# Where tiles begin inside a 16-byte line: one of two weight buffers and the hidden tiles moved by 8 bytes

## The chip, the core and the metric

The kernel runs on one core of one Trainium2 chip. The metric is device time in microseconds (us), from start to end of one execution. A core has five engines with instruction streams of their own: TensorE (PE in the profile; its weight loads are listed apart, as PEld), VectorE (DVE), ScalarE (ACT), GpSimd (POOL) and the queue that issues transfers (SP). They work on one on-chip memory of 128 partitions. An operand of an instruction is, in every partition, a start address and a pattern of elements behind it. This document is about that start address.

## The reference

A network of four mixing layers and four feed-forward parts, all in float32, on 512 tokens of width 1024 (528 in the first half, with 16 more in front). What matters here is the matrix products. A feed-forward part is

```python
def swiglu(x, w_gate, w_up, w_down):
    return (jax.nn.silu(x @ w_gate) * (x @ w_up)) @ w_down
```

with 2816 hidden columns; around these parts stand products of 1024 by 256 up to 1024 by 3072 for the mixers' inputs and outputs (attention of three kinds, two linear recurrences, a gated convolution).

## The kernel before

**Products in three passes.** TensorE reads the float32r type, which has less than float32's precision. So each operand is split into a high part (rounded) and a low part (what is left), and a product is made of three matmuls: high x high, high weights x low data, low weights x high data. In `gemm_k` (L649) these are the pairs `(wh, hi), (wh, lo), (wl, hi)`. One operand is loaded into TensorE first (LDWEIGHTS, 128 columns, 16 in a few), then the other streams through it (MATMUL, 512 columns in the form "F", 264 in "W" and "H", 256 in the "T" forms and in the seven products below). While one matmul streams, the load of the next runs.

**Weights.** `weight_plan` (L142) lists 219 blocks of up to 1024 rows by 256 columns. Block b uses buffer b % 2. For each: a transfer into `raw` (`load_block`, L473), a rounding by ScalarE into `wh` (`split_high`, L611; in the seven products `seven_high`, L519), a subtraction by GpSimd into `wl` (`split_low`, L629, its instruction is L641; `seven_low`, L532, L535), then TensorE. ScalarE may write a buffer when TensorE has finished the block before the last. Each of `wh` and `wl` has both buffers, one behind the other; one weight tile k is 256 elements.

**Data.** In the second half (from about 700 us) the input of gate and up products is NH2 and NL2 (8 tiles of 512 elements each, high and low). In the first half it is NH1 and NL1, whose tiles are 528 elements, 2112 bytes, apart. The hidden values go to GH (ScalarE, L1242) and GL (VectorE, L1284, L1614) and are read by the down products, and in the same tiles lie the inputs of the output products of the attention and the convolution of the second half. All start addresses that TensorE's matmuls of L554, L660, L664, L667 and L670 use are multiples of 32 bytes. NH2, NL2, GH, GL, `wh` and `wl` all begin at the same place of a 256-byte period.

**Gates in seven products.** From hidden column 512 on, a gate block has form "S": one two by two split product with seven instead of eight parts (`seven_pe`, L538, matmuls in L554). Its left sides are either parts of the weight tile (A11, A12, A22, and the sum S1 in the place of A21, which isn't needed) or sums in tiles of their own (`swh`, `swl`); its right sides are NH2 and NL2 or formed tiles (`thi`, `tlo`). 36 blocks have this form, 84 matmuls of 256 columns in each, 48 of which load from `wh` or `wl`.

**Order.** Gate and up blocks alternate, gates at odd b and ups at even b, in groups of up to 8 hidden tiles; behind each group stand four down blocks. TensorE runs through them in the plan's order, with results in PSUM that VectorE takes away.

The layout is written by hand, in 4-byte elements from a base:

```python
    H = at("H", 0, [P, KT, T])
    raw = at("raw", 4224, [P, 2, KT, BC])
    wh = at("wh", 8320, [P, 2, KT, BC], F32R)
    wl = at("wl", 12416, [P, 2, KT, BC], F32R)
```

## Time and profile before

| | before |
|---|---|
| median of 3 runs | 2504.3 us |
| lowest and highest run | 2500.88 and 2507.38 us |
| span of the profiled run | 2503.9 us |
| mean granted clock of TensorE | 0.995 |
| matmuls | 14279 |
| HBM read, written | 213.53 MB, 2.12 MB |

The profile is of one execution. "Span" is from its first to its last instruction. Busy time of TensorE counts a matmul from its start to the end of its last result, and the next one starts before that; the time that one matmul costs in a dense sequence is the difference of two start times. In the granted clock 1.00 is 2.4 GHz and 0.50 is 1.2 GHz. In a group of instructions, `ps<-GH,wl` says that the result goes to PSUM and that GH and wl are the operands.

### The profile page before, as it was taken

How to read it: one execution, taken by the hardware profiler on the slowest of the kernel's cores; microseconds unless marked ns; L12 is line 12 of the kernel's file. 1: busy time of each engine (PE TensorE's matmuls, PEld its weight loads, DVE VectorE, ACT ScalarE, POOL GpSimd, SP SyncE). 2: the span in 40 equal slices, each digit the busy share in tenths (PEclk: the TensorE clock that was granted, in tenths of full speed). 3: DMA queues.
4: the chain of work that ended last, by engine and by line, in shares of the span. 5: the costliest groups of instructions: out<-in, count | busy, mean ns of one | idle time of the engine just before them, and what ended most of it. 6: DMA issues, size and time to landing. Idle time of an engine off the chain costs nothing.

```text
span 2503.9 us, 35008 instructions
## 1 busy us (share of the span) xinstructions
PE 2457.6 (98%) x14279; PEld 2087.2 (83%) x14279; DVE 1211.0 (48%) x1948; ACT 1007.4 (40%) x1658; POOL 1374.0 (55%) x1010
## 2 busy tenths in 40 slices
PE   8999999999999999999999999999999999999999
PEld 7899779876678888877688988888988888888887
DVE  5666444245576242456573434462524543633333
ACT  4423444246563333437553433442423312433331
POOL 4233344421258686643167767586766454568673
PEclk9999999999999999999999999999999999999999
DMA  4223103210133333322123232323332322232322
GB/s 139 67 68 94 35 24 121 81 55 18 44 103 102 101 102 101 95 63 74 35 90 115 93 107 85 117 84 106 96 102 89 114 95 91 84 118 85 118 84 85
DMA packets 215881, 217.90 MB, mean 87 GB/s; under 512 B 10615, under 2 KB 213106, under 8 KB 215722
## 3 DMA queue, kind: packets, MB, share of 16 engines
q1 hardware_dynamic: 215520, 215.61, 27.1%
q8 instruction: 114, 1.87, 0.3%
q14 instruction: 45, 0.37, 0.0%
q10 hardware_dynamic: 202, 0.06, 0.0%
HBM read 213.53 MB, written 2.12 MB: 86 GB/s over the span
## 4 chain that ended last, share of the span: by engine, by line
PE 89%; DVE 5%; ACT 3%; POOL 1%; issue 1%; DMA 1%; SPq 0%; DVEq 0%; ACTq 0%
PE ps L667 53%; PE ps L554 14%; PE ps L660 6%; PE ps L670 5%; PE ps L664 2%; PE ps L1020 2%; ACT wh L622 1%; PE ps L1055 1%; POOL wl L641 1%; DVE tsum L599 1%; PE ps L1037 1%; PE ps L2317 1%; PE ps L2378 1%; PE ps L1818 1%; ACT bf L588 0%
## 5 line engine op out<-in xcount | busy, mean ns | idle before, releaser
L641 POOL TENSOR_TENSOR wl<-raw,wh 128x512 fp32r<-128x512 f32 (+1 forms) x650 | 863.9, 1359 | 1046.4 <-ACT wh L622 1031.7
L667 PE MATMUL ps<-NH,wh 128*128 128x512 f32 (+1 forms) x1248 | 493.3, 395 | 5.0 <-POOL wl L641 2.8
L667 PE MATMUL ps<-NL,wh 128*128 128x512 f32 (+1 forms) x1248 | 488.5, 391 | 0.0
L667 PE MATMUL ps<-NH,wl 128*128 128x512 f32 (+1 forms) x1248 | 487.6, 391 | 0.0
L622 ACT ACTIVATE wh<-raw 128x2048 fp32r<-128x2048 f32 (+5 forms) x182 | 310.6, 1707 | 430.5 <-PE ps L667 330.8
L667 PE MATMUL ps<-GH,wh 128*128 128x512 f32 x824 | 323.0, 392 | 0.0
L667 PE MATMUL ps<-GH,wl 128*128 128x512 f32 x824 | 320.7, 389 | 0.0
L667 PE MATMUL ps<-GL,wh 128*128 128x512 f32 x824 | 320.7, 389 | 0.0
L667 PEld LDWEIGHTS ps<-NH,wh 128*128 128x128 f32 (+1 forms) x1248 | 234.8, 188 | 61.0 <-issue 8.0
L667 PEld LDWEIGHTS ps<-NH,wl 128*128 128x128 f32 (+1 forms) x1248 | 234.7, 188 | 50.9
L667 PEld LDWEIGHTS ps<-NL,wh 128*128 128x128 f32 (+1 forms) x1248 | 234.8, 188 | 49.2 <-issue 1.4
L1292 DVE SCALAR_TENSOR_TENSOR H<-ps,H 128x512 f32<-128x512 f32 x96 | 66.4, 691 | 310.9 <-PE ps L667 310.8
L535 POOL TENSOR_TENSOR wl<-raw,wh 128x512 fp32r<-128x512 f32 x108 | 173.6, 1621 | 27.6 <-ACT wh L530 27.6
L667 PEld LDWEIGHTS ps<-GH,wh 128*128 128x128 f32 x824 | 154.7, 188 | 32.8 <-issue 1.0
L667 PEld LDWEIGHTS ps<-GH,wl 128*128 128x128 f32 x824 | 154.7, 188 | 32.3
L667 PEld LDWEIGHTS ps<-GL,wh 128*128 128x128 f32 x824 | 154.7, 188 | 31.4
L535 POOL TENSOR_TENSOR swl<-ssum,swh 128x512 fp32r<-128x512 f32 x108 | 154.2, 1459 | 0.0
L530 ACT ACTIVATE wh<-raw 128x512 fp32r<-128x512 f32 x108 | 63.7, 621 | 178.2 <-PE ps L667 72.0
L1284 DVE TENSOR_TENSOR GL<-tmp,GH 128x512 fp32r<-128x512 f32 x88 | 74.4, 845 | 102.2 <-ACT GH L1242 102.2
L1242 ACT ACTIVATE GH<-tmp 128x512 fp32r<-128x512 f32 x88 | 55.4, 629 | 158.8 <-DVE tmp L1282 158.7
L1282 DVE TENSOR_TENSOR tmp<-sg,tmp 128x512 f32<-128x512 f32 x88 | 88.7, 1008 | 36.3 <-ACT sg L1235 33.8
L670 PE MATMUL ps<-wh,NH 128*128 128x256 f32 (+1 forms) x320 | 90.9, 284 | 0.2 <-ACT dv L1995 0.2
(470 smaller groups left out, 5038.9 us busy)
## 6 DMA issues: line engine op xcount, KB each, us to landing
raw<-in_ffn_w_gate SPq DMA_DIRECT2D x44, 1024.0 KB, 5.3
raw<-in_ffn_w_up SPq DMA_DIRECT2D x44, 1024.0 KB, 5.3
raw<-in_ffn_w_down SPq DMA_DIRECT2D x32, 1024.0 KB, 5.1
raw<-in_w_in_ab SPq DMA_DIRECT2D x15, 1024.0 KB, 5.4
raw<-in_w_in_cd SPq DMA_DIRECT2D x14, 1024.0 KB, 5.0
raw<-in_ffn_w_down SPq DMA_DIRECT2D x16, 768.0 KB, 4.4
raw<-in_c_w_in SPq DMA_DIRECT2D x12, 1024.0 KB, 5.1
raw<-in_w_out_ab SPq DMA_DIRECT2D x8, 512.0 KB, 3.4
```

The lines of the kernel that those rows point to most:

```text
L530: nc.scalar.activation(seven_left(b, name, wh, swh), seven_full(b, name), ACT.Copy).then_inc(S("weights_high"), 1)
L535: nc.gpsimd.tensor_tensor(seven_left(b, name, wl, swl), seven_full(b, name), seven_left(b, name, wh, swh).bitcast(F32), ALU.subtract).then ...
L554: last = nc.tensor.matmul(o, seven_left(b, left, w, e)[:, k, :], seven_right(right, plain, formed)[:, k, :], start=left in ("A11", "S1", " ...
L622: nc.scalar.activation(wh[:, b % 2, 0:k, 0:w], raw[:, b % 2, 0:k, 0:w], ACT.Copy).then_inc(S("weights_high"), 1)
L641: nc.gpsimd.tensor_tensor(wl[:, b % 2, ks, 0:w], raw[:, b % 2, ks, 0:w], wh[:, b % 2, ks, 0:w].bitcast(F32), ALU.subtract).then_inc(S("wei ...
L660: last = nc.tensor.matmul(ps[0:m1 - m0, bank + h, 0:T // 2], w[:, s, k, m0:m1], x(k)[:, h * (T // 2):(h + 1) * (T // 2)], start=start, sto ...
L667: last = nc.tensor.matmul(ps[0:m1 - m0, bank, 0:SEQ], w[:, s, k, m0:m1], x(k), start=start, stop=stop)
L670: last = nc.tensor.matmul(ps[0:n_tok, bank, 0:total], x(k)[:, c0:c0 + n_tok], w[:, s, k, 0:total], start=start, stop=stop)
L1242: nc.scalar.activation(GH[:, 2 * p_ + i, :], tmp[:, i, 0:SEQ], ACT.Copy).then_inc(S("hidden_high"), 1)
L1282: nc.vector.tensor_tensor(tmp[:, i, 0:SEQ], sg[:, i, :], tmp[:, i, 0:SEQ], ALU.mult).then_inc(S("hidden"), 1)
L1284: nc.vector.tensor_tensor(GL[:, 2 * p_ + i, :], tmp[:, i, 0:SEQ], GH[:, 2 * p_ + i, :].bitcast(F32), ALU.subtract).then_inc(S("hidden_low" ...
L1292: nc.vector.scalar_tensor_tensor(out=H[:, m, META:T], in0=ps[:, bank_of(u), :], scalar=0.5, in1=H[:, m, META:T], op0=ALU.mult, op1=ALU.add ...
```

## The change

Four tiles are laid out anew. H and raw begin 32 bytes earlier. The two weight buffers are no longer two halves of wh and of wl: the even buffer (high part, then low part) begins at element 12416, the odd one at 8312 + 2. The odd one's parts so begin 8 bytes past a multiple of 16, and 24 bytes ahead of the place in the 256-byte period that they had. The even one keeps its place in that period. GH and GL become one tensor, in which GH begins 8 bytes past where it did, and GL right behind it, 8 bytes past where it did too. NH1, NL1, NH2, NL2, the sums and the formed tiles stay. All uses of `wh` and `wl` are rewritten from `wh[:, s, ...]` to `wh[s][:, ...]`; instructions, waits and transfers are the same in number and order.

```diff
-    H = at("H", 0, [P, KT, T])
-    raw = at("raw", 4224, [P, 2, KT, BC])
-    wh = at("wh", 8320, [P, 2, KT, BC], F32R)
-    wl = at("wl", 12416, [P, 2, KT, BC], F32R)
+    H = at("H", -8, [P, KT, T])
+    raw = at("raw", 4216, [P, 2, KT, BC])
+    w_even = at("w_even", 12416, [P, 2 * KT * BC], F32R)
+    w_odd = at("w_odd", 8312, [P, 2 * KT * BC + 8], F32R)
+
+    def weight_tile(base, at_):
+        return base[:, at_:at_ + KT * BC].rearrange("p (k c) -> p k c", k=KT)
+    wh = [weight_tile(w_even, 0), weight_tile(w_odd, 2)]
+    wl = [weight_tile(w_even, KT * BC), weight_tile(w_odd, 2 + KT * BC)]
...
-    GH = at("GH", GA + 40, [P, KT, SEQ], F32R)
-    GL = at("GL", GB - 88, [P, KT, SEQ], F32R)
+    hidden = at("hidden", GA + 40, [P, 2 * KT * SEQ + 8], F32R)
+    GH = hidden[:, 2:2 + KT * SEQ].rearrange("p (k c) -> p k c", k=KT)
+    GL = hidden[:, 2 + KT * SEQ:2 + 2 * KT * SEQ].rearrange("p (k c) -> p k c", k=KT)
...
-                last = nc.tensor.matmul(ps[0:m1 - m0, bank, 0:SEQ], w[:, s, k, m0:m1], x(k), start=start, stop=stop)
+                last = nc.tensor.matmul(ps[0:m1 - m0, bank, 0:SEQ], w[s][:, k, m0:m1], x(k), start=start, stop=stop)
```

## Rows read from the trace of the kernel before

**Rows 1.** Page, part 1: busy time (share of the span), instructions of each engine
```profile
PE 2457.6 (98%) x14279; PEld 2087.2 (83%) x14279; DVE 1211.0 (48%) x1948; ACT 1007.4 (40%) x1658; POOL 1374.0 (55%) x1010
```
**Rows 2.** Page, part 4: the chain that ended last, by engine and by line
```profile
PE 89%; DVE 5%; ACT 3%; POOL 1%; issue 1%; DMA 1%; SPq 0%; DVEq 0%; ACTq 0%
PE ps L667 53%; PE ps L554 14%; PE ps L660 6%; PE ps L670 5%; PE ps L664 2%; PE ps L1020 2%; ACT wh L622 1%; PE ps L1055 1%; POOL wl L641 1%; DVE tsum L599 1%; PE ps L1037 1%; PE ps L2317 1%; PE ps L2378 1%; PE ps L1818 1%; ACT bf L588 0%
```
**Rows 3.** Busy time by stretch (from:to, length, busy us and instructions, granted clock)
```profile
1290.00:1640.00 350.00, 349.71 (x1895) 304.11 (x1894) 155.40 (x199) 133.13 (x188) 247.90 (x177) 1.00 0.31 100
```
**Rows 4.** Groups of instructions: line, operands, form, count | busy us, mean ns
```profile
L667 PE MATMUL ps<-GH,wh 128*128 128x512 f32 x824 | 323.0, 392 | 0.0
L667 PE MATMUL ps<-GH,wl 128*128 128x512 f32 x824 | 320.7, 389 | 0.0
L667 PE MATMUL ps<-GL,wh 128*128 128x512 f32 x824 | 320.7, 389 | 0.0
L554 PE MATMUL ps<-thi,wh 128*128 128x256 f32 x288 | 81.6, 283 | 0.0
L554 PE MATMUL ps<-NH,wh 128*128 128x256 f32 x288 | 81.3, 282 | 0.0
```
**Rows 5.** Timeline of TensorE (start us, duration us): NH2, then GH tiles, first and last
```profile
859.69 0.39 PE L667 MATMUL ps<-NH,wh 128*128 128x512 f32 x1
...
861.73 0.39 PE L667 MATMUL ps<-NH,wh 128*128 128x512 f32 x1
...
1500.36 0.39 PE L667 MATMUL ps<-GH,wh 128*128 128x512 f32 x1
...
1511.92 0.39 PE L667 MATMUL ps<-GH,wh 128*128 128x512 f32 x1
```
**Rows 6.** The same at half clock, and that stretch's clock by stretch
```profile
17.23 0.63 PE L667 MATMUL ps<-NH,wl 128*128 128x512 f32 x1
...
19.36 0.63 PE L667 MATMUL ps<-NL,wh 128*128 128x512 f32 x1
...
17.30:19.70 2.40, 2.40 (x7) 1.91 (x6) 2.40 (x3) 2.40 (x3) 2.40 (x2) 0.50 0.00 0
```
**Rows 7.** Timeline of TensorE in a gate's seven products
```profile
868.20 0.28 PE L554 MATMUL ps<-NH,wh 128*128 128x256 f32 x1
...
869.16 0.28 PE L554 MATMUL ps<-NH,wl 128*128 128x256 f32 x1
```
**Rows 8.** Timeline of TensorE where only 16 columns are loaded
```profile
113.33 0.28 PE L670 MATMUL ps<-wh,NH 128*16 128x256 f32 x1
...
114.35 0.28 PE L670 MATMUL ps<-wh,NH 128*16 128x256 f32 x1
```
**Rows 9.** Timeline of the weight loads beside rows 5
```profile
1500.36 0.19 PEld L667 LDWEIGHTS ps<-GL,wh 128*128 128x128 f32 x1
```
**Rows 10.** Timeline of TensorE on NH1 tiles, 512 columns, a period of 12
```profile
399.04 0.40 PE L667 MATMUL ps<-NH,wh 128*128 128x512 f32 x1
399.27 0.40 PE L667 MATMUL ps<-NL,wh 128*128 128x512 f32 x1
399.51 0.40 PE L667 MATMUL ps<-NH,wl 128*128 128x512 f32 x1
...
401.82 0.40 PE L667 MATMUL ps<-NH,wh 128*128 128x512 f32 x1
```
**Rows 11.** The same with 256 columns and NH1 as the loaded operand
```profile
108.20 0.27 PE L670 MATMUL ps<-wh,NH 128*128 128x256 f32 x1
...
110.92 0.28 PE L670 MATMUL ps<-wl,NH 128*128 128x256 f32 x1
```
**Rows 12.** The same with 264 columns, in pairs, one row a pair
```profile
485.35 0.41 PE L660 MATMUL ps<-NH,wh 128*128 128x264 f32 x2
...
498.56 0.41 PE L660 MATMUL ps<-NH,wh 128*128 128x264 f32 x2
```
**Rows 13.** Timeline of DVE in the convolution: i = 0, then i = 1
```profile
1983.52 0.69 DVE L1598 TENSOR_TENSOR cu<-gcb,ps 128x512 f32<-128x512 f32 x1 [4.75 <-PE ps L667]
...
1985.48 1.54 DVE L1603 SCALAR_TENSOR_TENSOR cy<-cu,gain,cy 128x512 f32<-128x512 f32 x2
...
1989.02 0.69 DVE L1598 TENSOR_TENSOR cu<-gcb,ps 128x512 f32<-128x512 f32 x1 [1.27 <-PE ps L667]
...
1990.26 0.75 DVE L1603 SCALAR_TENSOR_TENSOR cy<-cu,gain,cy 128x512 f32<-128x512 f32 x1
```
**Rows 14.** Busy time by stretch, two periods of gate and up (POOL fifth)
```profile
865.00:886.00 21.00, 21.00 (x134) 19.11 (x133) 9.83 (x14) 6.40 (x11) 14.38 (x11) 1.00 0.33 101
886.00:907.00 21.00, 21.00 (x134) 19.11 (x133) 11.49 (x15) 9.16 (x16) 18.60 (x14) 1.00 0.32 101
```
**Rows 15.** Timeline of GpSimd in such a period ([idle before, releaser])
```profile
875.14 5.05 POOL L641 TENSOR_TENSOR wl<-raw,wh 128x512 fp32r<-128x512 f32 x4 [6.62 <-ACT wh L622]
...
882.64 1.75 POOL L535 TENSOR_TENSOR wl<-raw,wh 128x512 fp32r<-128x512 f32 x1
884.35 1.74 POOL L535 TENSOR_TENSOR wl<-ssum,wh 128x512 fp32r<-128x512 f32 x1
...
890.28 3.45 POOL L535 TENSOR_TENSOR wl<-raw,wh 128x512 fp32r<-128x512 f32 x2
896.13 1.30 POOL L641 TENSOR_TENSOR wl<-raw,wh 128x512 fp32r<-128x512 f32 x1 [2.40 <-ACT wh L622]
```

More of the change, by code:

```diff
@@ L497, in seven_left @@
             row, col = int(name[1]) - 1, int(name[2]) - 1
-            return tile[:, b % 2, QT * col:QT * col + QT, P * row:P * row + P]
-        return tile[:, b % 2, 0:QT, P:2 * P] if name == "S1" else extra[:, int(name[1]) - 2, :, :]
+            return tile[b % 2][:, QT * col:QT * col + QT, P * row:P * row + P]
+        return tile[b % 2][:, 0:QT, P:2 * P] if name == "S1" else extra[:, int(name[1]) - 2, :, :]
     def seven_right(name, plain, formed):
@@ L621, in split_high @@
         k, w = BLOCKS[b].kts, blk_cols(b)
-        nc.scalar.activation(wh[:, b % 2, 0:k, 0:w], raw[:, b % 2, 0:k, 0:w], ACT.Copy).then_inc(S("weights_high"), 1)
+        nc.scalar.activation(wh[b % 2][:, 0:k, 0:w], raw[:, b % 2, 0:k, 0:w], ACT.Copy).then_inc(S("weights_high"), 1)
     def split_first_high(act, h):
@@ L626, in split_first_high @@
         act.wait_ge(S("raw_ready_0" if h else "raw_first"), 16)
-        nc.scalar.activation(wh[:, 0, ks, :], raw[:, 0, ks, :], ACT.Copy).then_inc(S("weights_high" if h else "first_high"), 1)
+        nc.scalar.activation(wh[0][:, ks, :], raw[:, 0, ks, :], ACT.Copy).then_inc(S("weights_high" if h else "first_high"), 1)
     def split_low(pool, b):
@@ L640, in split_low @@
             ks = slice(k0, min(k, k0 + 2))
-            nc.gpsimd.tensor_tensor(wl[:, b % 2, ks, 0:w], raw[:, b % 2, ks, 0:w], wh[:, b % 2, ks, 0:w].bitcast(F32), ALU.subtract).then_inc(S("weights_low"), 1)
+            nc.gpsimd.tensor_tensor(wl[b % 2][:, ks, 0:w], raw[:, b % 2, ks, 0:w], wh[b % 2][:, ks, 0:w].bitcast(F32), ALU.subtract).then_inc(S("weights_low"), 1)
     def wait_slot(pe, u):
@@ L659, in gemm_k @@
                 for h in range(2):
-                    last = nc.tensor.matmul(ps[0:m1 - m0, bank + h, 0:T // 2], w[:, s, k, m0:m1],
+                    last = nc.tensor.matmul(ps[0:m1 - m0, bank + h, 0:T // 2], w[s][:, k, m0:m1],
                                             x(k)[:, h * (T // 2):(h + 1) * (T // 2)], start=start, stop=stop)
@@ L663, in gemm_k @@
                 m0, c0 = i // 2 * P, i % 2 * (T // 2)
-                last = nc.tensor.matmul(ps[:, bank, 0:T // 2], w[:, s, k, m0:m0 + P], x(k)[:, c0:c0 + T // 2], start=start, stop=stop)
+                last = nc.tensor.matmul(ps[:, bank, 0:T // 2], w[s][:, k, m0:m0 + P], x(k)[:, c0:c0 + T // 2], start=start, stop=stop)
             elif blk.form == "F":
                 m0, m1 = i * P, min(total, i * P + P)
-                last = nc.tensor.matmul(ps[0:m1 - m0, bank, 0:SEQ], w[:, s, k, m0:m1], x(k), start=start, stop=stop)
+                last = nc.tensor.matmul(ps[0:m1 - m0, bank, 0:SEQ], w[s][:, k, m0:m1], x(k), start=start, stop=stop)
             else:
                 c0, n_tok = token_tile(i) if blk.form == "T1" else (i * P, P)
-                last = nc.tensor.matmul(ps[0:n_tok, bank, 0:total], x(k)[:, c0:c0 + n_tok], w[:, s, k, 0:total], start=start, stop=stop)
+                last = nc.tensor.matmul(ps[0:n_tok, bank, 0:total], x(k)[:, c0:c0 + n_tok], w[s][:, k, 0:total], start=start, stop=stop)
         if k == blk.kts - 1:
@@ L688, in gemm_halves @@
                     for n, (weights, x) in enumerate(((wh, hi), (wh, lo), (wl, hi))):
-                        last = nc.tensor.matmul(o, weights[:, b % 2, k, i * P:(i + 1) * P], x(k)[:, h * w:(h + 1) * w],
+                        last = nc.tensor.matmul(o, weights[b % 2][:, k, i * P:(i + 1) * P], x(k)[:, h * w:(h + 1) * w],
                                                 start=k == 0 and n == 0, stop=k == blk.kts - 1 and n == 2)
```

## The prediction, made before the changed kernel was run
> **What bounds the kernel now.** I read the page's first part, then its chain of work, then the groups of instructions, and last the timeline of TensorE, matmul by matmul. TensorE is busy for 2457.6 of the 2503.9 us [rows 1], and of the chain that ended last 89% are matmuls, 53% those of L667 alone [rows 2]. No other engine passes 55% [rows 1]. In the 350 us from 1290 to 1640 it is busy for 349.71 [rows 3]. So the time is the number of matmuls times the step from one matmul's start to the next, and all that matters in this change is whether that step becomes another. It moves no instruction, wait or transfer: only start addresses. Busy means are of no use here (392 ns for a matmul that starts every 227 ns, [rows 4, 5]), so every number below is a difference of start times.
>
> **What a step consists of.** At half clock (granted 0.50, the level of 1.2 GHz) 512 columns take 2.13 us for 5 matmuls, 426 ns each [rows 6]: one column a cycle and nothing beside it. At full clock (1.00, 2.4 GHz) the same 512 columns would be 213.3 ns. The rows show more:
> - 512 columns of the hidden tiles GH, GL (51 matmuls in 11.56 us) and of NH2, NL2 (9 in 2.04 us): 226.7 ns, so 13.3 ns over the columns [rows 5].
> - 256 columns, full weight load (8 in 0.96 us): 120.0 ns, again 13.3 over 106.7 [rows 7].
> - 256 columns, a weight load of only 16 columns (9 in 1.02 us): 113.3 ns, 6.7 over [rows 8].
> So 6.7 ns come with every matmul at this clock, and another 6.7 ns come with the load of 128 weight columns, which starts with the matmul it runs beside (1500.36 in both lists, [rows 5, 9]). I call this second half the clash: two streams that read the same memory. That it depends on addresses the first layers show. There NH1 and NL1 have rows of 528 elements, so a tile's start, counted in steps of 256 bytes against that of the weights, is off by 0, 64, 128 or 192 bytes in turn; everywhere in [rows 5] and [rows 7] it is off by 0. The step there is 231.7 ns for 512 columns (12 matmuls in 2.78 us, [rows 10]) and 118.3 for 256 (23 in 2.72 us, [rows 11]). A start 32 bytes off also occurs: the second half of each pair of 264 columns begins 1056 bytes into a tile. 108 of these took 13.21 us, 122.3 ns each, 12.3 over their 110.0 [rows 12], with nothing in the pairs that sets the second halves apart. No row has a start that isn't a multiple of 16 bytes. The change goes where the trace has nothing, and the prediction is a choice between bounds.
>
> **Part 1, the hidden tiles 8 bytes on.** They are read by 3 x 824 = 2472 matmuls of 512 columns [rows 4] (down products, the two output products that use these tiles). From below, the most that can go is the clash: 226.7 - 220.0 = 6.67 ns each, 16.5 us. From above, they lose the common 256-byte position and go to the 231.7 ns of [rows 10]: 5.0 ns each, +12.4 us. The nearest row in distance is offset 0, with no change at all. I take the lower bound, for this reason: weights are fetched at half the pace of the moving columns (the load of 128 fills most of a step of 256), so each 16-byte line of weights falls on the beginning of a line of the moving tile when both start on a line. Eight bytes put the moving tile's line changes midway between, for both weight buffers (shifting the weights by the same 8 bytes moves them by a whole line's time of the moving stream). That no collision is left is my reading, not a row. -16.5 us.
>
> **Part 2, the odd weight buffer 8 bytes on.** By the block plan all gates of the feed-forward parts are odd, all their up products even; down products alternate. Read from the odd buffer against an unshifted tile are: the gates in seven products, 6 groups of 288 = 1728 matmuls of 256 columns [rows 4]; 816 of 512 columns (384 for the two gate blocks of each feed-forward part that aren't in seven products, 288 for the odd input blocks of the convolution, 144 for those of the latent stage); 1668 in the first half. Bounds below: 1728 x 6.67 = 11.5 us, 816 x 6.67 = 5.4 us, and for the 1668 of the first half 336 x 11.7 ns (231.7 - 220.0) and 1332 x 5.0 (118.3 - 113.3), 10 us: together -27 us. Bounds above: 816 x 5.0 = +4.1 us; the 256-column ones gain at that mean, 1728 x 1.7 = -2.9 us. By the argument above a shift of the slower stream alone keeps line on line. I take 0, and -27 and +4 for the range.
>
> **Part 3, the other engines.** ACT writes the odd high parts, GpSimd (POOL) reads them and writes the odd low parts, DVE writes GL. The nearest rows: L1598 writes cu 8 bytes past a line for i = 0 and on a line for i = 1, 0.69 us both; L1603 reads it 4 and 8 bytes past for i = 0, two in 1.54 us, and 12 bytes past for i = 1, 0.75 us [rows 13]. VectorE doesn't mind; 0 for it and, as the nearest rows there are, for ACT. GpSimd has no such row. In a period of gate and up (21 us) it is busy 14.38 and 18.60 us [rows 14], and waits 6.62 and 2.40 us for ACT before the up block [rows 15]. The odd tile's four differences take 1.75 + 1.74 + 3.45 = 6.94 us of that. They can be a third slower before the 2.40 us are gone, and this wait is the cover: 0. H and raw move by 32 bytes and stay on a line: 0.
>
> **Sum.** 2503.9 - 16.5 = 2487.4 us for a profiled run; the median of the three runs is 0.4 us above the span, so 2487.8, say 2488 us.
>
> **Rivals.**
> (a) Everything parts: what the shift does for the moving stream it does for the weights too. -16.5 - 27 = -43.5, 2461 us. For it: weight lines also change place. Against: in time they move by one line of the other stream.
> (b) Nothing happens: 2504 us, within 0.3% (7.5 us, about what a measurement can tell). For it: the dependence seen is on steps of 64 bytes, and 32 bytes off [rows 12] stays within 1 ns of the full-load value of [rows 7]. A stall of one matmul may also put both streams into step again, whatever they started with.
> The Trainium skill, "TensorE: Matmul & The Clock Gate", "Step-by-step: what each phase is for", says that TensorE has two independent read ports to SBUF and that the next load takes nothing from the running matmul. By that rule there is no clash to remove, and this rival would hold; the trace disagrees in so far as the surplus is 6.7 ns with a load of 16 columns and 13.3 with one of 128 [rows 7, 8]. The same page's "Back-to-back issue gap" has 2.5 ns over the columns for a lone matmul stream; by it 10.8 ns of the 13.3 would have another source than issue.
> (c) Slower, by one mechanism: the common 256-byte position of moving and weight tiles is itself what gives 226.7. At 512 columns 231.7 is what the rows show without it [rows 10]. Place: down and output products, and the 816. Price: (2472 + 816) x 5.0 = 16.4, less 2.9 for the seven products, +13.5: 2518 us. It decides from the point where 8 or 24 bytes count as another position. For it: it is the only dependence on addresses that the trace does show. Against: these were offsets of 64 bytes and more, and the 264-column halves 32 bytes off show no price.
> (d) GpSimd is slower at starts off 16 bytes. If its four odd differences took twice as long, 6.9 - 2.4 to 6.6 us per gate would show, 0.3 to 4.5 us, x 36 gates: up to 160 us. Chance 0.03.
>
> **Chances.** The forecast (moving stream parts from the weights) 0.28, (a) or something between it and the forecast 0.14, (b) 0.25, (c) 0.30, (d) 0.03. Faster by over 0.3% is 0.42, within 0.3% 0.25, slower 0.33. The range: below 2464 only a full (a), 0.06 left out; above, (c) with some matmuls at 236 instead of 232 ns (single gaps in [rows 10] reach 240) would add another 8 us, 2526; beyond it 0.10. Range 2464 to 2526. As both signs hold much of the chance, the forecast's own range stands beside it: 2480 to 2496, 8 us each way for terms that I took at 0 (a third of part 2's 27 us, half of part 1).
>
> **What would show it.** In the timeline of TensorE: matmuls on GH and GL start every 220 ns (forecast), 227 (b) or 232 (c), in even and odd down blocks alike; if the even ones gain and the odd ones don't, it is the difference between the two starts that counts and not the place of the moving one, and part 1 is worth half, 8 us. The gates' seven products with the odd tile stay at 120.0 (forecast) or go to 113.3 (a); up products, which read nothing that is shifted, stay at 226.7 in every case. L641 and L535 keep 1.3 and 1.75 us, else (d). The prediction is wrong if the streams fall into step on their own, or if a line begun in its middle costs the moving stream a fetch that it can't hide.

## The result, and the profile after the change

The changed kernel takes 2518.61 us (median of 4 runs, 2514.73 to 2521.42), the kernel before, run beside it, 2505.16 us (4 runs). The ratio is 1.0058, 95% interval 1.0044 to 1.0072: slower by 0.6%, 11 to 18 us. The forecast was 2488 us and faster. The span of the profiled run is 2519.6 us, 15.7 more than before, at the same mean granted clock (0.995). In the changed file every line of the old one from L495 on stands 6 lines further down (L667 is L673, L554 is L560, L641 is L647, L535 is L541).

Page of the kernel after, parts 1 and 4 (answering [rows 1, 2]):
```profile
PE 2476.9 (98%) x14279; PEld 2097.9 (83%) x14279; DVE 1173.3 (47%) x1948; ACT 1008.0 (40%) x1658; POOL 1282.9 (51%) x1010
...
PE 93%; DVE 3%; ACT 2%; POOL 1%; issue 1%; DMA 0%; SPq 0%; DVEq 0%; ACTq 0%
```
TensorE is busy for 19.3 us more with the same 14279 matmuls, its share of the chain goes from 89% to 93%. And two engines that the prediction left as they were have become quicker: GpSimd is busy for 91 us less, VectorE for 38 us less.

Timeline of TensorE after the change (start us, us from the first start to the last end, operands, count): a down block with odd weights, then one with even weights, then the first and the last of 48 matmuls of an odd gate block and of the first and last of 48 of the up block behind it. These answer [rows 5]:
```profile
1350.01 11.36 PE L673 MATMUL ps<-hidden,w_odd 128*128 128x512 f32 x48
...
1361.21 11.36 PE L673 MATMUL ps<-hidden,w_even 128*128 128x512 f32 x48
...
1286.19 0.40 PE L673 MATMUL ps<-NH,w_odd 128*128 128x512 f32 x1
...
1297.06 0.39 PE L673 MATMUL ps<-NH,w_odd 128*128 128x512 f32 x1
...
1297.29 0.39 PE L673 MATMUL ps<-NH,w_even 128*128 128x512 f32 x1
...
1307.97 0.40 PE L673 MATMUL ps<-NH,w_even 128*128 128x512 f32 x1
```
A matmul of 512 columns is shown 0.40 us long, so 48 of them take (11.36 - 0.40) / 47 = 0.2332 us from start to start. (Taken over all starts in the trace it is 233.33 ns.) Before, it was 226.67, so the change is +6.67 ns, in even and odd down blocks alike. The odd gate block is at 10.87 / 47 = 231.2 ns (before 226.7). The up block, which reads nothing that was shifted, is at 10.68 / 47 = 227.2, as in its like before (1313.83 to 1324.51, also 10.68).

Seven products after the change, first and last of 84 matmuls of 256 columns, answering [rows 7]:
```profile
1308.20 0.28 PE L560 MATMUL ps<-NH,w_odd 128*128 128x256 f32 x1
...
1318.08 0.28 PE L560 MATMUL ps<-thi,w_odd 128*128 128x256 f32 x1
```
9.88 / 83 = 119.0 ns, 0.9 less than the 119.9 before. (The mean over all such blocks of a part is 119.2.)

So the gain forecast for part 1 has the opposite sign, and part 2 has a small price and a small gain. Summed over starts, the second feed-forward part (ffn1; the four are ffn0 to ffn3), from its first matmul to its last, splits up as in this table. The first feed-forward part, ffn0, and the latent stage stand ahead of it, the convolution behind ffn2. The gates' column has two small matmuls in it that stand between the gates. The first 709 us aren't used: they vary by 7 us between the profiled runs of these kernels (704.0 to 711.1), while the later feed-forward parts of one kernel agree within 0.3 us.

| ffn1, us | gates, 96 x 512 col. | ups, 528 x 512 | seven products, 756 x 256 | downs, 527 x 512 | whole part |
|---|---|---|---|---|---|
| before | 23.03 | 120.53 | 90.66 | 119.45 | 353.7 |
| after | 23.13 | 120.04 | 90.15 | 122.97 | 356.3 |
| hidden tiles alone | 22.87 | 120.49 | 90.63 | 122.70 | 356.7 |
| odd buffer alone | 23.13 | 120.04 | 89.94 | 120.82 | 353.9 |

The 0.49 us that the ups lost are not shorter steps. Before, the first up block has one wait in it. TensorE before, in that up block:
```profile
1296.12 0.39 PE L667 MATMUL ps<-NH,wl 128*128 128x512 f32 x1
1296.80 0.50 PE L667 MATMUL ps<-NH,wh 128*128 128x512 f32 x1 [0.29 <-POOL wl L641]
```
The starts lie 0.68 and then 0.34 us apart instead of 0.23, 0.56 us lost to GpSimd's low part. After the change no such gap is left. The timelines of GpSimd and VectorE some 15 to 20 us earlier, where the odd buffer's low parts are made, before (L641, L599) and then after (L647, L605), show what led there:
```profile
1272.76 7.02 POOL L641 TENSOR_TENSOR wl<-raw,wh 128x512 fp32r<-128x512 f32 x4 [5.40 <-ACT wh L622]
...
1278.56 3.57 DVE L599 TENSOR_TENSOR tsum<-bf,tsum 128x1024 f32<-128x1024 f32 x2
```
```profile
1277.54 5.23 POOL L647 TENSOR_TENSOR w_odd<-raw,w_odd 128x512 fp32r<-128x512 f32 x4 [5.72 <-ACT w_odd L628]
...
1283.77 2.47 DVE L605 TENSOR_TENSOR tsum<-bf,tsum 128x1024 f32<-128x1024 f32 x2
```
Four differences into the odd buffer take 5.23 us instead of 7.02. Of VectorE's four sums there, the first two take 3.90 instead of 3.47 us and the last two 2.47 instead of 3.57, 0.67 us less together. Against the start of the part, VectorE's next operation, then ACT's rounding, then GpSimd's next low parts come some 0.57 us earlier for it, as much as the wait was long. The wait is gone in both kernels that have the odd buffer shifted, and is there with the hidden tiles alone.

ffn0 begins while low parts are late in any case, and gains more: its longest steps go from 1.40 to 0.55 us (at the end of a gate) and from 2.28 to 1.60 us (seven products). With the smaller ones some 1.9 us of waiting are gone there.

The sum for the whole kernel is then: hidden tiles 2472 x 6.67 = +16.5 us; 816 matmuls of 512 columns with the odd buffer x 4.5 = +3.7; seven products 3024 x -0.67 = -2.0; waits, -1.9 in ffn0 and 3 x -0.56; ups 2112 x 0.14 = +0.3. Together +14.9. Between the starts of the first and last matmul of each part the trace has +1.6 (ffn0), +2.4 (latent stage), +2.6, +2.8 and +2.8 (the other three), +2.6 (convolution): +14.8 us, and +0.9 in the first 709 us, 15.7 in the spans.

### The profile page after: what moved, and what is told of

It reads as the page before. It is cut to its first block, busy times and chain, and to the rows that moved or that the text cites. A ratio compares the mean times of both kernels' runs of the same rounds, so it can differ in the third digit from the quotient of the medians.

```text
span 2519.6 us, 35008 instructions
## 1 busy us (share of the span) xinstructions
PE 2476.9 (98%) x14279; PEld 2097.9 (83%) x14279; DVE 1173.3 (47%) x1948; ACT 1008.0 (40%) x1658; POOL 1282.9 (51%) x1010
## 4 chain that ended last, share of the span: by engine, by line
PE 93%; DVE 3%; ACT 2%; POOL 1%; issue 1%; DMA 0%; SPq 0%; DVEq 0%; ACTq 0%
PE ps L673 57%; PE ps L560 14%; PE ps L666 6%; PE ps L676 5%; PE ps L670 2%; PE ps L1026 2%; PE ps L1061 1%; PE ps L1043 1%; PE ps L2323 1%; PE ps L1824 1%; PE ps L2384 1%; PE ps L695 0%; POOL w_odd L541 0%; POOL swl L541 0%; PE ps L2189 0%
## 5 line engine op out<-in xcount | busy, mean ns | idle before, releaser
L647 POOL TENSOR_TENSOR w_even<-raw,w_even 128x512 fp32r<-128x512 f32 (+2 forms) x398 | 517.2, 1331 | 686.0 <-ACT w_even L628 672.3
L673 PE MATMUL ps<-NH,w_even 128*128 128x512 f32 x1792 | 565.3, 391 | 3.2 <-DVE NL L783 1.9
L647 POOL TENSOR_TENSOR w_odd<-raw,w_odd 128x512 fp32r<-128x512 f32 x252 | 286.6, 1166 | 464.4 <-ACT w_odd L628 463.2
L673 PEld LDWEIGHTS ps<-NH,w_even 128*128 128x128 f32 x1792 | 335.1, 187 | 79.1 <-issue 5.3
L673 PE MATMUL ps<-NL,w_even 128*128 128x512 f32 (+1 forms) x896 | 349.7, 390 | 0.0
L673 PE MATMUL ps<-hidden,w_even 128*128 128x512 f32 x1248 | 298.7, 397 | 0.0
L673 PE MATMUL ps<-hidden,w_odd 128*128 128x512 f32 x1224 | 292.6, 397 | 0.0
L673 PEld LDWEIGHTS ps<-hidden,w_even 128*128 128x128 f32 x1248 | 238.5, 192 | 52.1 <-issue 0.5
L673 PEld LDWEIGHTS ps<-hidden,w_odd 128*128 128x128 f32 x1224 | 233.8, 192 | 50.7 <-issue 0.5
L673 PE MATMUL ps<-NH,w_odd 128*128 128x512 f32 x704 | 230.0, 400 | 0.0
L673 PEld LDWEIGHTS ps<-NL,w_even 128*128 128x128 f32 (+1 forms) x896 | 167.7, 187 | 34.5 <-issue 0.2
L541 POOL TENSOR_TENSOR w_odd<-raw,w_odd 128x512 fp32r<-128x512 f32 x108 | 152.2, 1422 | 30.3 <-ACT w_odd L536 30.3
L673 PEld LDWEIGHTS ps<-NH,w_odd 128*128 128x128 f32 x704 | 133.4, 189 | 32.2 <-issue 1.9
L541 POOL TENSOR_TENSOR swl<-ssum,swh 128x512 fp32r<-128x512 f32 x108 | 152.3, 1438 | 0.0
L673 PE MATMUL ps<-NL,w_odd 128*128 128x512 f32 x352 | 139.5, 396 | 0.0
L560 PE MATMUL ps<-thi,w_odd 128*128 128x256 f32 x576 | 114.5, 281 | 0.0
```

Of the source, the lines that this page charges most:

```text
L541: nc.gpsimd.tensor_tensor(seven_left(b, name, wl, swl), seven_full(b, name), seven_left(b, name, wh, swh).bitcast(F32), ALU.subtract).then ...
L560: last = nc.tensor.matmul(o, seven_left(b, left, w, e)[:, k, :], seven_right(right, plain, formed)[:, k, :], start=left in ("A11", "S1", " ...
L647: nc.gpsimd.tensor_tensor(wl[b % 2][:, ks, 0:w], raw[:, b % 2, ks, 0:w], wh[b % 2][:, ks, 0:w].bitcast(F32), ALU.subtract).then_inc(S("wei ...
L673: last = nc.tensor.matmul(ps[0:m1 - m0, bank, 0:SEQ], w[s][:, k, m0:m1], x(k), start=start, stop=stop)
```

## The experiments

**Hidden tiles alone.** The kernel before, with GH and GL 8 bytes on (`mla` is the latent stage; `tiles` takes a base and a shift in elements of 4 bytes).
```diff
-    GH = at("GH", GA + 40, [P, KT, SEQ], F32R)
-    GL = at("GL", GB - 88, [P, KT, SEQ], F32R)
+    hidden = at("hidden", GA + 40, [P, 2 * KT * SEQ + 128], F32R)
+    G_SHIFT = {'ffn0': (2, 2), 'ffn1': (2, 2), 'ffn2': (2, 2), 'ffn3': (2, 2), 'mla': (2, 2), 'conv': (2, 2)}
+    GH = {n: tiles(hidden, a) for n, (a, _) in G_SHIFT.items()}
+    GL = {n: tiles(hidden, KT * SEQ + b) for n, (_, b) in G_SHIFT.items()}
```


> GH and GL begin 8 bytes later, everything else as before. Both theories below put the price of the change mostly here. Period theory: only the difference of the two starts within 256 bytes counts, so down products go from 226.7 to some 232 to 233.3 ns; 2472 x 6.6 = +16 us. Line theory: a moving tile that begins in the middle of a 16-byte line costs the same. A third one, that the weights' shift is what slows the down products, expects 0.

Measured: 2519.38 us against 2505.5, ratio 1.0059 [1.0036, 1.0083]. First and last of 48 matmuls of a down block with even weights:
```profile
1355.17 0.40 PE L675 MATMUL ps<-hidden,wh 128*128 128x512 f32 x1
...
1366.11 0.39 PE L675 MATMUL ps<-hidden,wl 128*128 128x512 f32 x1
```
10.94 / 47 = 232.8 ns, in odd blocks the same; gates, ups and seven products as before, the wait of 0.29 us too. This edit alone costs what the whole change costs.

**Odd weight buffer alone.** The changed kernel, with the hidden tiles back in their old place.
```diff
-    GH = hidden[:, 2:2 + KT * SEQ].rearrange("p (k c) -> p k c", k=KT)
-    GL = hidden[:, 2 + KT * SEQ:2 + 2 * KT * SEQ].rearrange("p (k c) -> p k c", k=KT)
+    GH = hidden[:, 0:KT * SEQ].rearrange("p (k c) -> p k c", k=KT)
+    GL = hidden[:, KT * SEQ:2 * KT * SEQ].rearrange("p (k c) -> p k c", k=KT)
```


> The change without the shift of GH and GL: the odd weight buffer 8 bytes past a line, H and raw 32 bytes earlier. Period theory: odd down blocks and odd gate blocks of 512 columns leave 226.7 for 231 to 233, even ones stay; some 1236 + 816 matmuls x 4 to 6.6 ns less 2 us of the seven products, +7 to +12 us. Line theory with the moving side at fault: 0 for the down products. GpSimd's odd differences stay at 1.09 us in both.

Measured: 2505.77 us against 2505.5, ratio 1.0006 [0.9995, 1.0017]. Down blocks with odd and with even weights:
```profile
1346.98 11.26 PE L673 MATMUL ps<-hidden,w_odd 128*128 128x512 f32 x48
...
1358.08 11.07 PE L673 MATMUL ps<-hidden,w_even 128*128 128x512 f32 x48
```
Odd 10.87 / 47 = 231.2 ns, even 10.68 / 47 = 227.2. So the 1224 matmuls that read hidden tiles with odd weights and the 816 cost 4.5 ns each, 9.2 us, and almost nothing of it is left in the time. The table shows where it goes: in ffn1 downs +1.4, gates +0.1, but seven products -0.7 (118.97 ns) and the ups -0.5 (their wait), together +0.3 us. By parts the starts show -0.8 us in ffn0 (its longer waits shrink as above), +0.3, +0.5 and +0.4 in the other three, +0.4 in the latent stage, +1.8 in the convolution: +2.6 us, inside the interval of the ratio (-1.3 to +4.3 us). So this half of the change pays in steps and gets it back in seven products and waits. The 7 to 12 us that were expected of it didn't come, since the expectation had no such waits in it. In the whole change the hidden tiles' own +6.67 takes the place of that +4.5.

**Scans of the distance.** Every part of the model has its own copies of GH, GL, NH2 and NL2, so one kernel can hold a different shift in each of the four feed-forward parts (weights stay at multiples of 256 bytes). Three kernels were run so, each once: 2523.96, 2529.20 and 2530.34 us, against 2504 to 2506 before. In the diffs shifts are in elements of 4 bytes:
```diff
+    X_SHIFT = {'ffn0': (2, 2), 'ffn1': (4, 4), 'ffn2': (8, 8), 'ffn3': (16, 16), 'mla': (0, 0), 'conv': (0, 0)}
+    G_SHIFT = {'ffn0': (4, 4), 'ffn1': (8, 8), 'ffn2': (16, 16), 'ffn3': (32, 32), 'mla': (0, 0), 'conv': (0, 0)}
```


> Weights as before. In the four feed-forward parts GH and GL begin 16, 32, 64 and 128 bytes later, NH2 and NL2 8, 16, 32 and 64 bytes. Period theory: every one of these leaves 226.7 ns (up products, down products) for 231 to 234. Line theory: all but the 8 bytes of NH2 in the first part stay at 226.7.

> As scan_a, with GH and GL 4, 8, 192 and 248 bytes later and NH2 and NL2 128, 192, 248 and 256. Period theory: 233 everywhere but in the last part's up products (256 bytes, the same place again): 226.7. Line theory: 226.7 at 128, 192 and 256, more at 4, 8 and 248.

> More points of the curve, weights as before: GH and GL 48, 96, 160 and 224 bytes later, NH2 and NL2 160, 176, 208 and 224. Period theory: none of these under 226.7 ns at 512 columns (64 bytes gave 229, the others 231 to 238); in the seven products the 192 bytes that gave 114.6 instead of 119.7 ns have neighbours in between, 115 to 118.

Mean steps of 512-column matmuls, waits left out, some 520 of them for each value (hidden tiles in down blocks; plain tiles, NH2 and NL2, in up blocks):

| bytes past a multiple of 256 | 0 | 4 | 8 | 16 | 32 | 48 | 64 | 96 | 128 | 160 | 176 | 192 | 208 | 224 | 248 | 256 |
|---|---|---|---|---|---|---|---|---|---|---|---|---|---|---|---|---|
| hidden tiles, ns | 226.7 | 238.0 | 233.3 | 231.7 | 233.3 | 233.3 | 228.9 | 233.3 | 232.4 | 234.2 | | 233.3 | | 233.4 | 232.2 | |
| plain tiles, ns | 227.2 | | 233.3 | 231.8 | 233.4 | | 232.6 | | 232.5 | 234.1 | 231.5 | 233.5 | 234.6 | 233.3 | 231.7 | 227.3 |

The two ends in the timeline, hidden tiles at 4 bytes, then plain tiles at 256:
```profile
814.93 0.40 PE L675 MATMUL ps<-hidden,wh 128*128 128x512 f32 x1
...
826.12 0.40 PE L675 MATMUL ps<-hidden,wl 128*128 128x512 f32 x1
...
2173.70 0.39 PE L675 MATMUL ps<-x2h,wh 128*128 128x512 f32 x1
...
2184.36 0.39 PE L675 MATMUL ps<-x2h,wl 128*128 128x512 f32 x1
```
11.19 / 47 = 238.0 and 10.66 / 47 = 226.7 ns (226.7 in this block, which stands first; 227.3 over all). None of the 14 distances tried between 0 and 256 bytes is as good as 0; 8 bytes isn't special, 32 bytes costs as much. The period of 256 bytes, which [rows 10] only hinted at, is there.

The plain and the hidden row differ at 64 bytes by 3.7 ns. The plain value there is a mean of two levels, in up blocks whose places are all the same. Scan_a's first up block of ffn3, then one behind some seven products:
```profile
2166.20 0.39 PE L675 MATMUL ps<-x2h,wh 128*128 128x512 f32 x1
...
2176.96 0.39 PE L675 MATMUL ps<-x2h,wl 128*128 128x512 f32 x1
...
2209.49 0.40 PE L675 MATMUL ps<-x2h,wh 128*128 128x512 f32 x1
...
2220.46 0.40 PE L675 MATMUL ps<-x2h,wl 128*128 128x512 f32 x1
```
10.76 / 47 = 229.0 and 10.97 / 47 = 233.4 ns; the last nine of the part's eleven up blocks stand at 233.4. So the distance alone doesn't set the step: one set of places can run at two steps, and something other than the block's own places counts too. What it is no run shows. One product kind went the other way: 256-column products with a plain tile 192 bytes on stand at 114.6 ns instead of 119.7.

**Everything 8 bytes past a line, differences zero.** Both weight buffers, the plain tiles and the hidden tiles are all moved back by 24 bytes (`X_SHIFT`, too, is 2 elements in every part).
```diff
+    w_all = at("w_all", 8312, [P, 4 * KT * BC + 8], F32R)
+    wh = [weight_tile(2 + i * KT * BC) for i in (0, 1)]
+    wl = [weight_tile(2 + (2 + i) * KT * BC) for i in (0, 1)]
+    x2h = at("x2h", XA - 8, [P, KT * SEQ + 128], F32R)
+    x2l = at("x2l", XB - 8, [P, KT * SEQ + 128], F32R)
...
+    hidden = at("hidden", GA + 32, [P, 2 * KT * SEQ + 128], F32R)
+    G_SHIFT = {'ffn0': (2, 2), 'ffn1': (2, 2), 'ffn2': (2, 2), 'ffn3': (2, 2), 'mla': (2, 2), 'conv': (2, 2)}
```


> Both weight buffers, NH2, NL2, GH and GL begin 8 bytes past a 16-byte line, all 24 bytes ahead of where they were, so that their differences within 256 bytes are 0 again. Period theory: down products, up products and the convolution's inputs at 226.7 ns as before. Line theory: 233, as in the change. For GpSimd both buffers' differences should take 1.09 instead of 1.29 us, if it is the off-line start that made the odd ones faster.

Measured, in one run: 2532.15 us, span 2530.4. A down block (with one matmul of the block ahead of it) and all low parts of GpSimd at L653 (ns least/median/most):
```profile
1361.59 11.59 PE L679 MATMUL ps<-hidden,w_all 128*128 128x512 f32 x49
```
```profile
L653 POOL TENSOR_TENSOR w_all<-raw,w_all x650: 637/1095/2084, 15.1 to 2508.4; 128x512 fp32r<-128x512 f32 x161, 128x336 fp32r<-128x336 f32 x1, 128x320 fp32r<-128x320 f32 x1
```
(11.59 - 0.40) / 48 = 233.1 ns; ups stand at the same step, gates at 232.0 to 233.2. With a difference of zero the step is not 226.7, so the 256-byte difference isn't all: the common place has a price of its own. GpSimd is quick in both buffers now.

**Common shifts on a line.** Odd weights, plain and hidden tiles moved together by 16 bytes in ffn0, 32 in ffn1, 64 in ffn2, 192 in ffn3. Even weights stay.
```diff
+    def w_shift(b):
+        part = [n for n, v in sorted(FIRST.items(), key=lambda x: x[1]) if v <= b][-1]
+        return {"ffn0": 4, "ffn1": 8, "ffn2": 16, "ffn3": 48}.get(part, 0) if b % 2 else 0
```


> In each feed-forward part the odd weight buffer, NH2, NL2, GH and GL are moved together, onto a 16-byte line again: by 16 bytes in ffn0, 32 in ffn1, 64 in ffn2, 192 in ffn3; the even buffer stays at a multiple of 256 bytes. Odd gate and odd down blocks then have a difference of 0 on a line; even up and even down blocks have the moving tile off by that many bytes. Theory A (what counts is the difference of the two starts, and beside it whether they lie on a 16-byte line): odd 512-column blocks at 226.7 ns in all four parts, even ones at the values of the scans before (231.7, 233.3, 229 to 232, 233). Theory B (each stream's own place within 256 bytes counts): odd blocks above 226.7 too, 229 to 234. Seven products on the shifted plain tiles: 120.0 by A in all parts; by B another value, lowest (114 to 118) where both are 192 bytes on. Total: A +7 us, B +14 us against before.

Odd down blocks with everything 16 and then 32 bytes on, then the even down block behind the latter (tile 32 bytes on, weights at 0):
```profile
798.95 11.35 PE L690 MATMUL ps<-hidden,w_odd 128*128 128x512 f32 x48
...
1345.29 11.05 PE L690 MATMUL ps<-hidden,w_odd 128*128 128x512 f32 x48
...
1356.18 11.35 PE L690 MATMUL ps<-hidden,w_even 128*128 128x512 f32 x48
```
233.1, 226.7 and 233.3 ns; at 64 and 192 bytes together 226.9 and 227.4. So a common shift is nearly free at 32, 64 and 192 bytes, and not at 16 (nor at -24, above). For 512 columns theory A held but for its line: what fits these five shifts is a granule of 32 bytes, not of 16. Of the places tried, 226.7 to 227.6 ns came only where both conditions held: a difference of a multiple of 256 bytes, and both starts at a multiple of 32. For the seven products A's 120.0 came in no part: they stand at 118.2, 118.9, 118.3 and 118.0 ns, nearer to B, which had its lowest value in the last. (Their formed tiles and sums' weights hadn't moved.) The one run took 2511.72 us, 11.7 more than the one run of the kernel before beside it, between A's 7 and B's 14.

**Is there a clash with the weight load?** In the down blocks one in three, and then all but the first and last of a unit, load 16 weight columns instead of 128. The first kernel leaves out most of the low-weight term of its down products and the second seven eighths of their rows, so both are for measuring alone. First the line of the kernel with one in three, then that of the other:
```diff
+                if n == 2 and k < blk.kts - 1 and "down" in blk.weight[0]:
+                    m1 = m0 + 16
...
+                if not start and not stop and "down" in blk.weight[0]:
+                    m1 = m0 + 16
```


> Weights as before; GH and GL shifted by 8 bytes in ffn0, 0 in ffn1, 4 in ffn2, 16 in ffn3. In every down block the third product of a contraction step (low weights) loads and uses 16 weight columns instead of 128 (so the down products leave out most of the low-weight term, and the output is not the reference's). A matmul that runs beside the 16-column load shows what the moving tile's start costs with almost no weight load beside it. Theory A (the surplus is a clash with the weight load): those steps are 220.0 ns in all four parts, while the others keep 233.3, 226.7, 238 and 231.7. Theory B (a tile that begins off a line costs the moving stream fetches of its own): they are 220.0 at shift 0 and 16 bytes, and 226 to 232 at 4 and 8 bytes.

> Weights as before; GH and GL shifted by 0 bytes in ffn0, 8 in ffn1, 4 in ffn2, 32 in ffn3. In every down unit all products but the first and the last of its 24 or more load and use 16 weight columns instead of 128 (the down products leave out seven eighths of their result's rows, so the output is not the reference's). Here almost no weight load is left beside the moving stream, in a regular sequence. Theory A (the surplus over 213.3 ns is 6.7 ns per matmul and a clash with the weight load on top): 220.0 ns in all four parts. Theory B (a tile that begins off a line costs the moving stream fetches of its own, clash or no clash): 220 at 0 and 32 bytes, 226 to 232 at 8 and 4 bytes. Total: by A about 9 to 30 us less than before.

With one in three, in one run: 2519.82 us; down blocks at 231.5 ns with shift 0, 231.2 at 16 bytes, 233.2 (odd) and 235.7 (even) at 8, 237.8 at 4. The steps beside the short load itself are 231.3 at shift 0 and 228.0 at 16 bytes. With all, in one run: 2510.99 us, where the kernel before took 2508.31 beside it; 9 to 30 us less had been expected. Its timeline: a down block of ffn0 (shift 0); a load and the first and last matmul of a block in ffn1 (shift 8 bytes); first and last matmul of a block in ffn3 (shift 32 bytes):
```profile
807.38 0.40 PE L677 MATMUL ps<-hidden,wh 128*128 128x512 f32 x1
...
818.20 0.39 PE L677 MATMUL ps<-hidden,wl 128*128 128x512 f32 x1
...
1352.19 0.10 PEld L677 LDWEIGHTS ps<-hidden,wh 128*16 128x16 f32 x1
...
1352.18 0.39 PE L677 MATMUL ps<-hidden,wh 128*128 128x512 f32 x1
...
1363.06 0.40 PE L677 MATMUL ps<-hidden,wl 128*128 128x512 f32 x1
...
2243.23 0.39 PE L677 MATMUL ps<-hidden,wh 128*128 128x512 f32 x1
...
2254.00 0.39 PE L677 MATMUL ps<-hidden,wl 128*128 128x512 f32 x1
```
The load is 0.10 us long (0.19 in [rows 9]), and the steps are 10.82 / 47 = 230.2, 10.88 / 47 = 231.5 and 10.77 / 47 = 229.1 ns. Means over the parts, beside those with full loads:

| bytes past a multiple of 256 | 0 | 4 | 8 | 32 |
|---|---|---|---|---|
| full loads, ns | 226.7 | 238.0 | 233.3 | 233.3 |
| short loads, ns | 231.0 | 237.5 | 232.5 | 229.3 |

No step came to 220; no single one in these blocks is under 224. That settles one thing: the 226.7 with full loads isn't a floor plus a clash that goes when the load goes, since with seven eighths of the loading gone the matmuls at equal places became slower, by 4.3 ns. Both theories are out with it, as both had 220 at shift 0. But the price of a shift isn't the moving stream's alone either. Among short loads 8 bytes cost 1.5 ns more than shift 0, where among full loads they cost 6.7; 32 bytes are quicker than shift 0 by 1.7, where they cost 6.7; 4 bytes keep 6.5 of their 11.3. So most of what the change cost belongs to what full loads at equal places give (226.7) and a shifted tile loses. Why that sequence is quicker than one with short loads stays open.

**Can the places be used for a gain?** The scans' 114.6 ns at 192 bytes pointed to the seven products. First the weights of these products (and the sums' weights) 64 bytes on, which makes the same difference:
```diff
+            at_ = self.low * KT * BC + (16 if BLOCKS[b].form == "S" else 0)
...
-    swh = at("swh", 38528, [P, 3, QT, P], F32R)
+    swh = at("swh", 38544, [P, 3, QT, P], F32R)
```


> A version meant to beat both. Weights, NH2, GH and GL keep a difference of 0 (NH2 256 bytes later), but the weights of the gates in seven products, and the sums beside them, begin 64 bytes later than the others, so that the moving tiles stand 192 bytes past them. Period theory: the seven products go from 120.0 to some 115 ns, 3024 x 5 = -15 us; with the formed tiles gaining only 1.6 ns, as in the scan, still 1296 x 5 + 1728 x 1.6 = -9 us. Line theory: no change.

Measured: 2498.35 us against 2504.41, ratio 0.9977 [0.9968, 0.9987]. First and last of 84:
```profile
1300.44 0.28 PE L573 MATMUL ps<-x2h,w_odd 128*128 128x256 f32 x1
...
1310.22 0.28 PE L573 MATMUL ps<-thi,w_odd 128*128 128x256 f32 x1
```
9.78 / 83 = 117.8 ns in every kind of product from ffn1 on (117.3 in ffn0), not 114.6. The gain is 3 to 8 us by the interval, where 9 to 15 were expected. Then a kernel with other combinations in each part:

> Places in the gates' seven products, weights at a multiple of 256 bytes: plain moving tiles (N) and formed ones (T) shifted by (192, 0) bytes in ffn0, (192, 192) in ffn1, (0, 192) in ffn2, (192, 64) in ffn3; in ffn0, 1 and 3 the up weights and the weights of the other gates are moved by 192 bytes too, so that these keep a difference of 0. Down blocks as before. Theory A (the difference decides, each product by itself): 114.6 ns for every product whose moving tile is 192 bytes on, 120.0 where both are at 0; all of ffn1 at 114.6. Theory B (the sequence keeps a rhythm that its neighbours set): ffn1, where all differences are 192, comes to 117.7, as where the weights were moved by 64 bytes everywhere, and 114.6 shows only in the mixed parts. Up blocks at 227 in all parts. Total: 2490 to 2499 us.

All differences 192 bytes (ffn1): 117.1 in the mean; plain tiles alone 192 on (ffn0): 116.2, 119.1, 119.2, 115.1 by kind (own weights on plain and on formed tiles, sums' weights on formed and on plain ones), 117.7 together; 192 and 64: 117.8; formed tiles alone (ffn2): 118.9, 114.9, 114.1, 118.4, together 116.3. The one run took 2500.16 us, just above the 2490 to 2499 expected. So the step of a product hangs on its neighbours' places too, and theory B held in the main (117.1 for its 117.7). The best of these moves only the formed tiles within the 256-byte period, and its layout is this:
```diff
-    thi = at("thi", 34432, [P, 4, QT, QN], F32R)
-    tsum = at("tsum", 30336, [P, 4, QT, QN])
-    tlo = at("tlo", 30336, [P, 4, QT, QN], F32R)
-    swh = at("swh", 38528, [P, 3, QT, P], F32R)
+    thi = at("thi", 34480, [P, 4, QT, QN], F32R)
+    tsum = at("tsum", 30320, [P, 4, QT, QN])
+    tlo = at("tlo", 30320, [P, 4, QT, QN], F32R)
+    swh = at("swh", 38592, [P, 3, QT, P], F32R)
```
(swl, ssum and xs follow by 256 bytes.)

> The kernel before with the formed tiles thi and tlo 192 bytes past a multiple of 256 (weights, sums' weights and plain tiles stay on one). From the scans: plain products 118.9, formed ones 114.9 and 114.1 ns instead of 119.8, down and up blocks at 226.7. 3024 products: (864 x 4.9 + 864 x 5.7 + 1296 x 1.1)/1000 = 10.6 us less. Theory A (the places set the step, as the one part of the scan showed): all four feed-forward parts alike, total 2493 to 2496 us, ratio near 0.996, below the 0.9977 of the weights moved by 64 bytes. Theory B (what the one part showed hung on its neighbours): products near 117.7, 7 us less.

Measured: 2491.94 us against 2503.17, ratio 0.9954 [0.9936, 0.9971]. The 84 matmuls of a block, first and last, and between them first and last of 12 with the weights' own high and low parts (wh) and of 12 with the sums' (swh):
```profile
1307.06 0.28 PE L554 MATMUL ps<-NH,wh 128*128 128x256 f32 x1
...
1308.49 0.29 PE L554 MATMUL ps<-thi,wh 128*128 128x256 f32 x1
...
1309.76 0.28 PE L554 MATMUL ps<-thi,wl 128*128 128x256 f32 x1
1309.87 0.28 PE L554 MATMUL ps<-thi,swh 128*128 128x256 f32 x1
...
1311.12 0.28 PE L554 MATMUL ps<-thi,swl 128*128 128x256 f32 x1
...
1316.72 0.28 PE L554 MATMUL ps<-thi,wl 128*128 128x256 f32 x1
```
9.66 / 83 = 116.4 ns over all, 115.1 and 113.3 in these two groups (1.27 / 11 = 115.5 and 1.25 / 11 = 113.6 by the rounded rows). All parts are alike, as theory A had it; 3024 x (119.9 - 116.3) = 10.9 us, and the interval of the ratio is 7 to 16 us. This beats the kernel before, and the changed one with it.

## Why the prediction was wrong, point by point

- **Time is matmuls times step: right.** The differences of the times are accounted for by start-to-start steps and a few waits. The busy means would have said nothing of use (397 ns for hidden tiles, against 389 to 392 before, [rows 4], where the steps differ by 6.67).
- **What a step consists of, the "clash": wrong.** From 120.0 with a full load and 113.3 with 16 columns [rows 7, 8] I made a second half of the surplus that comes with the load, and put it into all matmuls. The two rows belong to products whose tiles differ in other things too (which operand is loaded, and from where), and the nine steps of [rows 8] aren't what a load of 16 columns gives. In the same trace of the kernel before another unit of the same kind, with 16 columns, stands at 2.28 / 19 = 120.0 ns:
```profile
440.78 0.28 PE L670 MATMUL ps<-wh,NH 128*16 128x256 f32 x1
...
443.06 0.28 PE L670 MATMUL ps<-wh,NL 128*16 128x256 f32 x1
```
Over all 179 dense steps of this kind the mean is 116.2, and the like products with full loads have 118.3 [rows 11]: 2 ns of difference, not 6.7. At 512 columns the short loads show no 220.
- **Part 1, the step that failed.** Of the two bounds, -6.67 and +5.0 ns, I took the lower one by the argument that 8 bytes put the line changes of the two streams midway between one another and so part them ("my reading, not a row"). Measured: +6.67 ns x 2472 = +16.5 us, and no step at 220 even with the load nearly gone. The half pace of the weights, on which the argument rests, stands in no row either: [rows 9] show a load of 0.19 us, longer than the step of 256 columns. The sign was wrong: equal places were the quick state, and the shift left it. The upper bound, taken from NH1's 231.7 [rows 10], was passed by a third: 231.7 is a mean over offsets of 0, 64, 128 and 192 bytes, and none of these stands 8 bytes past a line.
- **What the Trainium skill said against it.** The Trainium skill, "TensorE: Matmul & The Clock Gate", "Step-by-step: what each phase is for", has two independent read ports, and a load that takes nothing from the running matmul. The short loads agree in part: at equal places no step fell when the load shrank (226.7 to 231.0 ns). They don't agree at 32 bytes (233.3 to 229.3), and independent ports don't foresee that equal starts matter, which they do here (226.7 against 228.9 to 238.0). The Trainium skill, "Advanced Engine Details and Errata", "Memory Cachelines", has 16-byte lines in SBUF, the on-chip memory, with a penalty where each access goes to a different line. The line of 16 bytes doesn't sort what was measured: a common shift by 16 bytes, onto a line, still cost 6.4 ns, as much as one to 8 bytes past a line, and one by 32 cost nothing.
- **Part 2: taken at 0, with -27 and +4 as bounds.** It was +3.7 us for the 816, close to the upper bound (4.5 ns for 5.0), and -2.0 for the seven products in the whole change, -2.9 with the odd buffer alone (-2.9 in rival (c), by NH1, for the 1728). The 10 us that the first half might have given didn't show: its odd 256-column steps went from 118.2 to 119.7 ns, its odd 512-column ones from 231.7 to 231.4.
- **Part 3: wrong in a direction not considered.** GpSimd had a rival for being slower, none for being quicker. VectorE's own operation on shifted tiles did stay (GL's difference 844 ns after, 845 before). But the cover that I named, GpSimd's slack, wasn't there in every block: the first up block behind a part's opening gates waited 0.56 us, ffn0 up to 2.28 us at a time, and my two periods [rows 14, 15] weren't of that kind.
- **Rival (c), 0.30: what happened.** 2518 us were said and 2518.6 measured, partly by luck: 5.0 instead of 6.67 ns on the hidden tiles (4.1 us too little), against 3.6 us of waits that I hadn't seen shrink, and medians that differ by 13.5 us where the spans do by 15.7. Its mechanism is half of the truth. The common place in 256 bytes is necessary in every distance tried, as the scans show; a common place 16 bytes on, or 24 back, doesn't do.
- **"Against: the 264-column halves 32 bytes off show no price" [rows 12].** That was what kept (c) below the forecast. For 512 columns 32 bytes cost 6.7 ns. These halves belong to tiles whose rows are 2112 bytes apart and that aren't at equal places with the weights in the first place, so I read them now as unable to show it; no run tests that.
- **What would show it: it did.** Even and odd down blocks came out alike, ups unmoved; 233 ns rather than 232.

## What to carry to other kernels

In a dense sequence, take the step from start times and look at it by tile: this TensorE-bound kernel won or lost 0.5% by nothing but the start addresses of the tiles it reads. Moving tiles and weights at equal places in the 256-byte period, on 0, 32, 64 or 192 bytes, were the quickest here for 512 columns with full loads, and are the place to begin; for 256 columns scan the places, with all products in their order, since neighbours count. Take a price from a whole group of rows: nine steps of 113.3 ns stood in a trace that had twenty-one of 120.0 for the same kind. When a bound has two signs and a reason picks one, look whether any row has the new condition at all; if none has, the row that shows a price for the nearest change of the same kind weighs more than a mechanism of one's own.

## What the runs showed of the hardware that I had not expected

GpSimd's subtraction of 128x512 is quicker when its operands start 8 bytes past a 16-byte line. By line and operands (ns least/median/most), first of the kernel before, then of the kernel after, where only the odd buffer is shifted:
```profile
L641 POOL TENSOR_TENSOR wl<-raw,wh x650: 724/1291/2295, 13.8 to 2482.8; 128x512 fp32r<-128x512 f32 x161, 128x336 fp32r<-128x336 f32 x1, 128x320 fp32r<-128x320 f32 x1
```
```profile
L647 POOL TENSOR_TENSOR w_even<-raw,w_even x398: 732/1292/2285, 14.0 to 2498.1; 128x512 fp32r<-128x512 f32 x195, 128x336 fp32r<-128x336 f32 x2, 128x320 fp32r<-128x320 f32 x2
L647 POOL TENSOR_TENSOR w_odd<-raw,w_odd x252: 1082/1092/2082, 20.4 to 2489.3; 128x512 fp32r<-128x512 f32 x126
L541 POOL TENSOR_TENSOR w_odd<-raw,w_odd x108: 1082/1540/1555, 755.7 to 2458.6; 128x512 fp32r<-128x512 f32 x108
```
1291 and 1292 ns with weights on a line, 1092 off it; at L541, which has strides in both operands, 1540 against 1738 for the same line before. raw starts on a line in both; with both buffers shifted (above) it is 1095. The odd buffer had moved by 24 bytes within the 256-byte period too, and the kernel with common shifts tells the two apart. There the odd buffer stands 16, 32, 64 and 192 bytes on, always on a line, and the same line (L558 there) is as slow as before, in all four parts:
```profile
L558 POOL TENSOR_TENSOR w_odd<-raw,w_odd x108: 1283/1738/1784, 750.6 to 2449.6; 128x512 fp32r<-128x512 f32 x108
```
So, among the places tried, it is the start off a 16-byte line that makes it quicker, and not another place in the period. No run separates the high part, which is read, from the low part, which is written: both are 8 bytes past a line. Why a start off a line is quicker is open. VectorE's operands in the timelines above weren't shifted; its sums there changed their length (3.47 to 3.90, 3.57 to 2.47 us) beside the quicker GpSimd.

Several steps of TensorE come close to whole multiples of 16 cycles of 2.4 GHz: 226.67 ns is 544 cycles, 233.33 is 560, 120.0 is 288, 113.3 is 272. At many places the means lie between (231.7, 228.9, 117.8), and single steps vary. What sets such a grid no run shows.
